# A hybrid decoder step on Trainium2: read the old mLSTM states in one run, update them in threes, and add the SSD norm's squares on VectorE

### What is the reference?

```python
def token_mixers(u, states, pool_valid, lw):
    z, xbc, dt, q, k, v, ig, fg, og, up, gl = jnp.split(u @ lw['w_in'], _IN_OFFSETS, axis=-1)
    ...
    y, ssd_new = ssd_scan(x5, dtp, A, bm, cm, ssd_s)
    y_ssd = rms_norm(y.reshape(b, t, SSD_INNER) * jax.nn.silu(z), lw['ssd_norm_w'])
    ...
    h, C_new, n_new, m_new = mlstm_scan(qh, kh, vh, logi, logf, C_s, n_s, m_s)
    y_m = (head_norm(h) * lw['mlstm_norm_w']).reshape(b, t, M_INNER) * jax.nn.sigmoid(og)
    y_pool, pool_new = pool_mix(up, pool_s, pool_valid, lw['pool_w'], lw['pool_scale'])
    g = jax.nn.sigmoid(gl + lw['gate_b']).reshape(b, t, N_BRANCH, D_MODEL)
    merged = (g[:, :, 0] * (y_ssd @ lw['w_br_ssd']) + g[:, :, 1] * (y_m @ lw['w_br_mlstm'])
              + g[:, :, 2] * (y_pool @ lw['w_br_pool']))
    return merged @ lw['w_out'], new_states

def rms_norm(x, g):
    return x * lax.rsqrt(jnp.square(x).mean(-1, keepdims=True) + RMS_EPS) * g

# one block of mlstm_scan, per head (256 x 256 state C, 256 state n)
num = einsum('bhls,bshv->bhlv', wts, vc) + ws[..., None] * einsum('bhvk,blhk->bhlv', C, qc)
C = wprev[..., None, None] * C + einsum('bhs,bshv,bshk->bhvk', wsrc, vc, kc)
n = wprev[..., None] * n + einsum('bhs,bshk->bhk', wsrc, kc)
```

### What was edited?

Sample heads: all sixteen reads of a head stand in one run, and the sixteen update products come behind them in groups of three (the last one alone), with three fill units behind a group instead of one behind each product, two behind the fifth group and none behind the last product. On ScalarE the copy of the read result now comes before the halves that the fill completes in the meantime.

Norm: VectorE adds up the eight squares (seven additions into `SQ[0]`), and TensorE makes one product of the sum (two instructions, for the two halves of the tokens) behind the second QKV block. The root comes behind the third block's copies on ScalarE. VectorE merges gate halves 6 and 7 ahead of the reciprocal.

A semaphore that nothing used goes too. The diff:

```diff
@@ TensorE, norm
             pe.wait_ge(ssd_updone, 4)
-            for kt in range(KT):
-                pe.wait_ge(sq_ready, kt + 1)
-                for h in range(2):
-                    last = mm(PS[:, 4 + h, 0:HALF], mean, SQ[kt % 4][:, h * HALF:(h + 1) * HALF], start=kt == 0, stop=kt == KT - 1)
-                last.then_inc(ssq_psum, 1)
             dense_block("br2", 3, upt)
 
-            pe.wait_ge(sd_ready, 1)
-            for i in QKV:
+            for n, i in enumerate(QKV):
                 dense_block("qkvo", i, uT)
+                if n == 1:
+                    pe.wait_ge(sq_added, KT - 1)
+                    for h in range(2):
+                        last = mm(PS[:, 4 + h, 0:HALF], mean, SQ[0][:, h * HALF:(h + 1) * HALF], start=True, stop=True)
+                    last.then_inc(ssq_psum, 1)
             pe.wait_ge(evac_qk, 24)
@@ TensorE, sample_head
                         last = mm(PS[32 * r:32 * r + 32, 4, 0:257], qm[:, k, 4 * jh + r, :], CB[i % NCB][:, r, :],
                                   start=r > 0 and q == 0, stop=q == 3, tile_position=(0, 32 * r))
-                    if q == 3:
-                        last.then_inc(ml_inter, 1)
-                    for r in range(4):
-                        m = 4 * q + r
-                        if m >= 3:
-                            pe.wait_ge(ml_upd, u0 + m - 2)
-                        mm(PS[:, 5 + m % 3, 0:257], km[32 * r:32 * r + 32, jh, k * P:(k + 1) * P], vs[32 * r:32 * r + 32, :],
-                           start=True, stop=True, tile_position=(32 * r, 0)).then_inc(ml_st, 1)
-                        if m >= 2:
-                            fill(1)
+                last.then_inc(ml_inter, 1)
+                for m in range(16):
+                    k, jh, r = m // 8, m // 4 % 2, m % 4
+                    if m >= 3:
+                        pe.wait_ge(ml_upd, u0 + m - 2)
+                    mm(PS[:, 5 + m % 3, 0:257], km[32 * r:32 * r + 32, jh, k * P:(k + 1) * P], vs[32 * r:32 * r + 32, :],
+                       start=True, stop=True, tile_position=(32 * r, 0)).then_inc(ml_st, 1)
+                    if m % 3 == 2:
+                        fill(3 if m < 14 else 2)
@@ ScalarE
                 if i >= 4:
-                    act.wait_ge(ssq_psum, i - 3)
-                nc.scalar.activation(SQ[i % 4], proj[:, 12 + i, :], ACT.Square).then_inc(sq_ready, 1)
+                    act.wait_ge(sq_added, i - 3)
+                nc.scalar.activation(SQ[1 + (i - 1) % 3 if i else 0], proj[:, 12 + i, :], ACT.Square).then_inc(sq_ready, 1)
                 if i == 3:
                     gate_half(2, 6)
                     gate_half(2, 7)
-            act.wait_ge(ssq_psum, KT)
-            do(nc.scalar.activation(halves(SQ[0]), PS[:, 4:6, 0:HALF], ACT.Sqrt, bias=cc("eps")[:, 1:2]), sd_ready)
             for n, i in enumerate(QKV):
...
                     evac_half("qkvo", 2 * i + m, qkv_tile(2 * i + m))
+                if n == 2:
+                    act.wait_ge(ssq_psum, 1)
+                    do(nc.scalar.activation(halves(SQ[0]), PS[:, 4:6, 0:HALF], ACT.Sqrt, bias=cc("eps")[:, 1:2]), sd_ready)
...
-                empty_until(u + HEAD_FILL[0] + HEAD_FILL[1] - 4)
+                empty_until(u + HEAD_FILL[0])
                 act.wait_ge(ml_inter, h + 1)
@@ VectorE
+            for i in range(1, KT):
+                dve.wait_ge(sq_ready, i + 1)
+                do(v.tensor_tensor(SQ[0], SQ[0], SQ[1 + (i - 1) % 3], ALU.add), sq_added)
+            merge_half(2, 6)
+            merge_half(2, 7)
             dve.wait_ge(sd_ready, 1)
             do(v.reciprocal(SQ[1], SQ[0]))
             for i in range(8):
                 do(v.scalar_tensor_tensor(proj[:, 12 + i, :], proj[:, 12 + i, :], vv("ssd_norm_w", i), SQ[1],
                                           ALU.mult, ALU.mult), dve_step if i < 7 else br_ready)
-                if i == 3:
-                    merge_half(2, 6)
-            merge_half(2, 7)
```

More of the change, by code:

```diff
@@ L295, in program @@
         ssd_masks, s0_loaded, ssd_upd, ssd_updone = sem("ssd_masks"), sem("s0_loaded"), sem("ssd_upd"), sem("ssd_updone")
-        sq_ready, ssq_psum, sd_ready, br_ready, gate_ready, gate_used = (
-            sem("sq_ready"), sem("ssq_psum"), sem("sd_ready"), sem("br_ready"), sem("gate_ready"), sem("gate_used"))
+        sq_ready, sq_added, ssq_psum, sd_ready, br_ready, gate_ready, gate_used = (
+            sem("sq_ready"), sem("sq_added"), sem("ssq_psum"), sem("sd_ready"), sem("br_ready"), sem("gate_ready"), sem("gate_used"))
         evac_qk, og_ready = sem("evac_qk"), sem("og_ready")
@@ L321, in program @@
         back_got = [sem(f"back_got{c}") for c in range(len(CHUNKS))]
-        cmb_a, cmb_b, cmb_g, ln2_var, ln2_sd, y_done, zero_ready, r2_ready = (
-            sem(n) for n in ("cmb_a", "cmb_b", "cmb_g", "ln2_var", "ln2_sd", "y_done", "zero_ready", "r2_ready"))
+        cmb_a, cmb_b, cmb_g, ln2_var, ln2_sd, y_done, r2_ready = (
+            sem(n) for n in ("cmb_a", "cmb_b", "cmb_g", "ln2_var", "ln2_sd", "y_done", "r2_ready"))
         rows_zeroed, cT_loaded = sem("rows_zeroed"), sem("cT_loaded")
```

### Where does the old version spend its time?

How to read it: one execution, slowest core, us unless ns; L and a number is a source line. 1 busy time by engine, 2 the same in 40 slices (tenths; PEclk the granted TensorE clock), 3 DMA queues, 4 the chain that set the end, 5 groups by cost and what they waited for, 6 DMA issues and landing times.

```text
span 1478.4 us, 15402 instructions
## 1 busy us (share of the span) xinstructions
PE 1358.9 (92%) x6348; PEld 996.3 (67%) x6348; DVE 531.9 (36%) x1011; ACT 236.7 (16%) x332; POOL 155.1 (10%) x201
## 2 busy tenths in 40 slices
PE   5999899999999999999999999999999958999930
PEld 2788688877778888888888765567667834444410
DVE  0726415545345000004455533331235454112138
ACT  1122111121111000012232211111001111221110
POOL 1000005860000000000000001101000001000042
PEclk9999999999999999999999999999999958999975
DMA  9512211111422312121110444426554434999841
GB/s 392 223 61 83 63 57 60 32 57 57 181 94 113 112 58 86 57 86 44 43 58 30 141 144 143 128 113 215 228 220 197 149 150 152 356 353 357 302 144 67
DMA packets 31555, 207.24 MB, mean 140 GB/s; under 512 B 3736, under 2 KB 4088, under 8 KB 17272
## 3 DMA queue, kind: packets, MB, share of 16 engines
q1 hardware_dynamic: 17616, 148.98, 27.4%
q0 software_dynamic: 13872, 57.30, 11.0%
HBM read 174.63 MB, written 32.00 MB: 140 GB/s over the span
## 4 chain that ended last, share of the span: by engine, by line
PE 86%; DMA 6%; DVE 6%; ACT 1%; issue 1%; POOL 0%; SPq 0%; DVEq 0%; ACTq 0%; POOLq 0%
PE PS L600 54%; PE PS L1125 6%; PE PS L1037 4%; PE PS L1143 3%; PE PS L984 2%; DMA proj<-in_wexp 2%; PE PS L629 2%; DMA ring<-in_wexp 2%; PE PS L716 1%; DMA proj<-in_wstream 1%; PE PS L921 1%; PE PS L726 1%; PE PS L755 1%; PE PS L911 1%; PE PS L1116 1%
## 5 line engine op out<-in xcount | busy, mean ns | idle before, releaser
L600 PE MATMUL PS<-uT,ring 128*128 128x272 f32 x2688 | 645.7, 397 | 6.8 <-ACT proj L1244 6.6
L600 PEld LDWEIGHTS PS<-uT,ring 128*128 128x128 f32 x2688 | 504.4, 190 | 132.7 <-issue 26.4
L600 PE MATMUL PS<-proj,ring 128*128 128x272 f32 x768 | 181.6, 394 | 0.0
L600 PEld LDWEIGHTS PS<-proj,ring 128*128 128x128 f32 x768 | 144.7, 190 | 32.4 <-issue 2.8
L1125 PE MATMUL PS<-proj,work 128*128 128x512 f32 x160 | 70.7, 595 | 2.0 <-DMA proj<-in_wexp 2.0
L1752 DVE TENSOR_TENSOR work<-PS,tg 128x512 f32<-128x512 f32 x8 | 5.5, 692 | 177.1 <-PE PS L879 176.9
L1037 PE MATMUL PS<-ring,merged 128*128 128x256 f32 x256 | 57.3, 381 | 0.0
L1125 PEld LDWEIGHTS PS<-proj,work 128*128 128x128 f32 x160 | 29.6, 190 | 36.2 <-issue 33.6
L1037 PEld LDWEIGHTS PS<-ring,merged 128*128 128x128 f32 x256 | 47.9, 190 | 7.5 <-issue 1.2
L2053 DVE TENSOR_TENSOR work<-work,PS 128x256 f32<-128x256 f32 x16 | 6.7, 421 | 109.7 <-ACT work L1446 109.7
L1125 PE MATMUL PS<-ring,work 128*128 128x512 f32 x96 | 44.4, 617 | 1.7 <-DMA ring<-in_wexp 1.7
(11 more groups left out here) (430 smaller groups left out, 1398.8 us busy)
## 6 DMA issues: line engine op xcount, KB each, us to landing
ring<-in_wstream SPq DMA_DIRECT2D x79, 1024.0 KB, 5.0
proj<-in_wexp SPq DMA_DIRECT2D x10, 3072.0 KB, 12.8
ring<-in_wexp SPq DMA_DIRECT2D x6, 3072.0 KB, 12.8
expert_rows<-proj SPq DMA_DIRECT2D x16, 512.0 KB, 12.5
proj<-in_caug POOLq DMA_DIRECT2D x10, 514.0 KB, 5.3
out_cm_s<-proj POOLq DMA_DIRECT2D x10, 514.0 KB, 3.9
proj<-in_wstream SPq DMA_DIRECT2D x4, 1024.0 KB, 16.0
expert_rows<-proj POOLq DMA_DIRECT2D x1, 4096.0 KB, 14.2
```

Source lines behind the costliest of these rows:

```text
L600: last = mm(acc(mi)[:, h, :], wblk(b % RING, kt, mi), rhs[:, kt, h * HALF:(h + 1) * HALF], start=kt == 0, stop=kt == KT - 1)
```

### How fast was the old version?

| | |
|---|---|
| median of 3 runs | 1481.81 us |
| lowest and highest | 1476.79, 1486.4 us |
| the profiled execution | 1480.28 us, span 1478.4 us |
| mean granted TensorE clock | 0.962 |
| TensorE busy | 1358.9 us, 92% of the span |
| VectorE / ScalarE / GpSimd busy | 531.9 / 236.7 / 155.1 us |
| mean DMA rate | 140 GB/s, 207.24 MB |
| norm's products | 459.3 to 466.7 us of the span |
| sample heads | 838.5 to 1010.8 us of the span |

### What happened to the run time?

New time over old: 0.977, so faster.

The changed kernel takes 1445.3 us (median, 1444.2 to 1448.7), the kernel before 1480.4 us in the same comparison. The ratio is 0.977 with a 95% interval of 0.9745 to 0.9786. Predicted were 1446 us and a gain of 35.0. That 35.1 us were measured is in part luck: the same kernel, run once more in a later comparison, took 1447.9 us against 1479.6, a gain of 31.6.

The account below looks back on a forecast made before the run. TensorE, busy 92% of the span, was taken as the bound. Heads 28.6 plus norm 6.4 us made 35.0 off 1480.28, giving 1445.3, or 1446.8 by the median; stated 1446, range 1439 to 1458.

Parts of the forecast that it names:

- The account of a head: Sample heads: update products, fills and reads save 5.00, 1.75 and 0.41 us; 26.66 becomes 19.5 per head, 28.6 us for four.
- Overlap behind waits: Sample heads: groups of three overlap fully despite semaphore waits and wrapped row groups; nothing lost, at worst 20 us in all.
- Rival 1: Sample heads: groups don't overlap behind their waits; costs 10 to 20 us, time 1456 to 1466; chance 0.10.
- The norm: Norm: sixteen products against the mean matrix go and two come behind the second QKV block; saves 6.4 us.
- The late root: Norm: root moves behind the third block's copies, scalings end at 531.6; dependent work has over 100 us, cost nothing.
- Cover by the fills: Sample heads: VectorE's three updates take 1.52 us, a fill of three 2.94, so VectorE is done 1.4 us early.
- State loads: Sample heads, one read run: later heads leave 15.6 us for a landing of at most 7.1, so loads stay hidden.
- the 8 in hand: Sample heads, later heads' last state load: hidden with 8 us to spare before the reads.
- Rival 3: Sample heads: state loads come late and the kernel is slower, 1504 us; needs landings of 27 us; chance 0.02.
- Accumulators emptied late: Sample heads: ScalarE empties accumulators too late, one half a head 4 us late costs 16 us, 1462; chance 0.08.
- a longer stretch there: Behind the heads: time to the end stays as before, moving up as a block; growth would show the prediction wrong.

Follow-up runs that it names:

- pairs: Changed kernel with update products in groups of two, eight groups and seven fills of two units a head: 1453.7 us, ratio 0.982.
- split reads: Changed kernel with reads again in four runs of four, each before its buffer's first update, and ScalarE's copy back behind the fill's halves: 1449.3 us, ratio 0.9804.
- one row group: Changed kernel with all update products on rows 0 to 31 of the array, not row group m % 4: 1463.6 us, ratio 0.988.
- the run at the old place: Changed kernel with the product of the summed squares back ahead of the last pool branch block: 1453.7 us, ratio 0.983.
- the run with thin fills: Changed kernel with one fill unit behind each of the first four groups and ten behind the fifth: 1452.5 us, ratio 0.9825.
- the late states: Changed kernel with the prompt state's store ahead of four state loads and buffer 2 loaded last, before head 0: 1452.0 us, ratio 0.980.
- the heads alone: Kernel before with only the sample heads' part of the change: 1452.9 us against 1479.9, ratio 0.982.

### Why was the prediction right?

*The account of a head.* Update products, fills and reads were sized from the chain, and each term came out as computed: 3.82 us of update products, 13.8 of fills, 1.87 of reads. The profile after shows it, and in the runs with pairs, with split reads and with one row group the heads became longer by the forecast amount, to 0.1 us.

*Overlap behind waits.* This was the bound with 20 us in it. Taking no loss was right: 0.64 us for each group, with waits and wrapped around. Rival 1 fell with the first profile, and the run on one row group shows what no overlap at all costs, 17 us.

*The norm.* 6.3 us for 6.4. The late root costs nothing, as predicted, and the scalings end at 531.0 for a predicted 531.6. What I had not weighed is how much hung on the place, which the run at the old place shows.

*Cover by the fills.* Right in kind. The size of its loss, tried in the run with thin fills, was put at 8 us and measured 5.4.

*State loads.* No wait for them in the changed kernel. I had taken 7.1 us as the longest landing; with the denser heads the ten loads of L511 now need up to 9.5:

```profile
DMA to landing us min/median/max: 5.2/5.6/9.5
```

So the step was a little too sure, with 6 us left of the 8 in hand. Rival 3 would still need landings of 27 us to make the kernel slower. That a late load costs time at all is shown by the late states.

*Accumulators emptied late.* Nothing of it appeared: TensorE has no wait for ScalarE in the heads, and they took 143.4 us where the sum of TensorE's own work gives 143.5 (172.1 - 28.6).

*What is not explained by the sum* is the 1.8 us more behind the heads. The prediction had named a longer stretch there as a sign of being wrong, since everything behind the heads should only move up. Here is that stretch before and after (us, PE, PEld, DVE, ACT, POOL, granted clock, DMA share, GB/s):

```profile
1010.60:1478.40 467.80, 378.00 (x1634) 234.03 (x1634) 168.53 (x267) 59.84 (x87) 48.59 (x48) 0.89 0.61 225
974.80:1444.40 469.60, 378.12 (x1635) 233.38 (x1634) 168.80 (x267) 59.86 (x87) 48.35 (x48) 0.89 0.60 224
```

TensorE's busy time is the same to 0.1 us, and its idle time went from 89.8 to 91.5 us. Over fourteen profiles the stretch ranged from 467.7 to 472.3 us, with the changed kernel at 469.6 and 472.2, so 1.8 us are inside the scatter. But all other kernels save the one with pairs lie above the 467.8 us of before, of which there is one profile. Whether a part of the 1.8 us belongs to the change stays open.

### What carries over to other kernels?

Products that use a quarter of the array's rows are worth gathering until the banks run out, since here three or four on different row groups took the time of one. A head's price can then be read off the chain as entries into a run, waves of reads and units of fill. While TensorE waited for nothing, this forecast the heads within 0.3 us in three edits (6.6 for 6.6, 1.6 for 1.7, 5.2 for 4.9); where a wait came in, it was out by 2.6 us (8 for 5.4). Count banks by the time at which they are free, not by their names: one bank that lay idle between a copy and a fold was worth 4.9 us, the joining of the reads 1.7. And where TensorE needs a sum that another engine makes first, let it ask for the sum late, behind work that doesn't need it.

### What did the runs show that I had not expected?

A wait of TensorE can cost more than its length. Behind 4.78 us of waiting in one run and 2.8 us in another the granted clock read 0.55 and 0.50 in the stretches that followed, at or near the 1.2 GHz level, and the products ran at up to twice their time for some 3 and 6 us. It added 1.6 us to the first wait and 3.0 us to the second, so the shorter wait had the larger surcharge.

The same shows in the changed kernel behind the heads, where the products of `out_sample` wait for weights. Before (the first two rows), TensorE waited 0.98 us, ran eight products, and waited 1.41 us; the granted clock stayed at 1.00 and the next eight products took 1.07 us. After (the last row), it waited once, 2.62 us, and the clock was 0.50 for the next 6 us:

```profile
1109.08 1.07 PE L1019 MATMUL PS<-ring,merged 128*32 128x256 f32 x16 [0.98 <-DMA ring<-in_wstream]
1111.56 1.07 PE L1019 MATMUL PS<-ring,merged 128*32 128x256 f32 x16 [1.41 <-DMA ring<-in_wstream]
1076.01 1.93 PE L1017 MATMUL PS<-ring,merged 128*32 128x256 f32 x16 [2.62 <-DMA ring<-in_wstream]
```

The kernel with the heads alone had waits of 1.15 and 1.43 us there and kept its 1.07 us. The runs don't say what decided whether the clock fell, nor how long it stayed low.
